# Expert gathers 3 to 5 join the sharing of rows, six row slots, and a new order of the late weight tiles

## The diff under test

Gathers 3 to 5 become owners too, for rows of gathers 6 to 31; 29 gathers are in the search for pairs, not 26. Their second tokens' gates are gathered in one go after gather 6 and its wait, and `mates_weighted` of 3, 4 and 5 runs after the dots of gather 5. There are six slots; the sixth is the area `yt`, which holds tables of the pair search until the search has ended, so gather 5 waits for that. Half of the coded tables of the first half are made by GpSimd, not ScalarE. The last gather's v product goes by column halves into two banks of its own, and what follows it (sum, transposition, gain) by halves too. Gate tile 7 is now late as well; the late order is the projection halves, then gate tiles 7 to 15; the first three wait for the use of gather 28, the rest for that of gather 30. The second projection tile is multiplied before the last gather, and gate tiles 0 to 6 are taken in an order that lets the first half start early.

```diff
-EARLY = 8
+EARLY = 7
-SLOTS = 5
+SLOTS = 6
+OWNER_FROM = 3
-JOINED = PICKS - PLAIN
-FIRST_HALF = PK - PLAIN
-OWNERS = OWNER_END - PLAIN
+JOINED = PICKS - OWNER_FROM
+FIRST_HALF = PK - OWNER_FROM
+CODED = FIRST_HALF // 2
+OWNERS = OWNER_END - OWNER_FROM
-TILES += [("gate", k) for k in range(KC)]
+TILES += [("gate", k) for k in range(EARLY)]
 TILES += [("proj", k) for k in (1, 2)]
+TILES += [("gate", k) for k in range(EARLY, KC)]
+GATE_ORDER = sorted(range(KC), key=lambda k: (k >= EARLY, k % 4 // 2 if k < EARLY else 0, k))
-LATE = [("gate", k) for k in range(EARLY, KC)] + [("proj", 1), ("proj", 2)]
+LATE = [("proj", 1), ("proj", 2)] + [("gate", k) for k in range(EARLY, KC)]
-    return PLAIN <= n < OWNER_END
+    return OWNER_FROM <= n < OWNER_END
+def gated_with_row(n):
+    return owner(n) and n >= PLAIN
...
-    areas += [cut(ytreg, j * D, D) for j in range(2)]
-    freed = [PICKED[pick_slot(LATE_FROM - 3 + j // 2)][:, j % 2 * D:(j % 2 + 1) * D] for j in range(len(LATE) - 3)]
-    areas += freed[:-1] + [freed[-1][:, j * D // 2:(j + 1) * D // 2] for j in range(2)]
+    freed = [PICKED[pick_slot(PICKS - SLOTS + j // 2)][:, j % 2 * D:(j % 2 + 1) * D] for j in range(len(LATE) - 1)]
+    areas += [freed[0][:, j * D // 2:(j + 1) * D // 2] for j in range(2)] + freed[1:]
...
-                    sp.wait_ge(v_used, LATE_FROM)
-                if (kind, k) == LATE[-2]:
+                    sp.wait_ge(v_used, LATE_FROM - 1)
+                if (kind, k) == LATE[3]:
                     sp.wait_ge(v_used, LATE_FROM + 1)
...
             for n in range(PICKS - 1):
+                if n == SLOTS - 1:
+                    pool.wait_ge(seen_ready, 4)
+                    js = slice(CODED, FIRST_HALF)
+                    nc.gpsimd.tensor_tensor(SEEN[:, js, 1, :], SEEN[:, js, 0, :], CODEC[:, js].unsqueeze(2).broadcast_to([P, FIRST_HALF - CODED, PN]),
+                                            ALU.mult).then_inc(plan_set, 1)
+                    pool.wait_ge(found_ready, JOINED)
                 if n == PLAIN:
                     pool.wait_ge(skip_ready, 1)
                 if n >= SLOTS:
                     pool.wait_ge(v_used, n - SLOTS + 1)
                 gather(n)
                 if n == PLAIN:
                     pool.wait_ge(gidx_ready, 1)
                     pool.wait_ge(table_stored, 16)
-                if owner(n):
+                    for m in range(OWNER_FROM, PLAIN):
+                        gather_gates(m)
+                if gated_with_row(n):
                     gather_gates(n)
...
             choose_rows()
+            choose_mates()
             dot(2)
-            choose_mates()
-            for g in range(3, PICKS):
-                if g == KEPT_FROM:
-                    dve.wait_ge(u2_used, OWNERS)
+            name_mates()
+            for g in range(OWNER_FROM, PICKS):
+                if OWNER_FROM < g < PLAIN:
+                    dve.wait_ge(u2_used, g - OWNER_FROM)
                 dot(g)
                 if owner(g):
                     mates_dot(g)
+                if g == PLAIN - 1:
+                    for m in range(OWNER_FROM, PLAIN):
+                        mates_weighted(m)
+                elif owner(g) and g >= PLAIN:
                     mates_weighted(g)
...
                 if g == PICKS - 1:
                     first = tile("proj", 0)
...
+                    for j in range(2):
+                        project_half(tile("proj", 1 + j), 1, j).then_inc(tile_used, 1)
                     keep_awake(WARM)
...
+                if g == PICKS - 1:
+                    for j in range(2):
+                        for b in range(B4):
+                            ins = mm(blocks(LASTBANK[j], b, BW // 2), DG[:, g, :], PICKED[pick_slot(g)][:, D + BW * b:D + BW * (b + 1)][:, HALF[j]],
+                                     start=True, stop=True)
+                        ins.then_inc(v_used, 1)
...
-            for k in range(KC):
-                project(tile("gate", k), OWNT[:, chunk(k), :], 3, k == 0, k == KC - 1).then_inc(tile_used, 1)
-
-            for j in range(2):
-                project_half(tile("proj", 1 + j), 1, j).then_inc(tile_used, 1)
+            for n, k in enumerate(GATE_ORDER):
+                pe.wait_ge(h3t_ready, k % 4 // 2 + 1)
+                project(tile("gate", k), OWNT[:, chunk(k), :], 3, n == 0, n == KC - 1).then_inc(tile_used, 1)
```

More of the change, by code:

```diff
@@ L146, in owner @@
 def owner(n):
-    return PLAIN <= n < OWNER_END
+    return OWNER_FROM <= n < OWNER_END
+def gated_with_row(n):
+    return owner(n) and n >= PLAIN
 def landings(n):
-    return sum(1 + owner(m) for m in range(n % SLOTS, n + 1, SLOTS))
+    return sum(1 + gated_with_row(m) for m in range(n % SLOTS, n + 1, SLOTS))
 def layer_kernel(nc, d, out, gate_table):
@@ L225, in layer_kernel @@
     GAINF = stage[0:1, 3 * D:4 * D]
-    PICKED = [cut(later, 2 * j * D, 2 * D) for j in range(3)] + [cut(stage, 2 * j * D, 2 * D) for j in range(2)]
+    PICKED = [cut(later, 2 * j * D, 2 * D) for j in range(3)] + [cut(stage, 2 * j * D, 2 * D) for j in range(2)] + [cut(ytreg, 0, 2 * D)]
     def pick_slot(n):
@@ L317, in layer_kernel @@
     SEEN = cut_half(ytreg, 0, JOINED, 2, PN)
[L318 to L323, removed]
+    IDENTH = cut_half(COS, 4 * PN, P)
+    WHOT, WHOHOT = cut(work, 3072, 2, P), cut_half(work, 3072 + 2 * P, OWNERS, Q)
+    JUNK = cut(ring[:, RING_POS["query", KC - 1] % RING, :], 0, D)
     FIRSTH = cut_half(ring[:, RING_POS["query", KC - 1] % RING, :], 0, JOINED, PN)
@@ L346, in layer_kernel @@
     PROJBANK = (0, 5)
-    WARMBANK = 6
+    LASTBANK = (7, 6)
+    H3BANK = (2, 4)
+    WARMBANK = 1
     SEENBANK = 5
-    TURNBANK = (6, 7, 0, 1, 2, 3, 6)
-    LOOKBANK = (0, 1, 2, 3, 6, 7, 0)
+    TURNBANK = (6, 7, 0, 1, 2, 3, 6, 7)
+    LOOKBANK = (0, 1, 2, 3, 6, 7, 0, 1)
     WHOBANK = (6, 7)
@@ L395, in layer_kernel @@
     who_ready, who_mm, whot_ready, x2_mm, u2_used = (sem(n) for n in ("who_ready", "who_mm", "whot_ready", "x2_mm", "u2_used"))
-    gated, owned, gelu2_ready = (sem(n) for n in ("gated", "owned", "gelu2_ready"))
+    folded, gelu2_ready, first_gates = (sem(n) for n in ("folded", "gelu2_ready", "first_gates"))
     def x_bank(t, f):
@@ L484, in gather_gates @@
             def gather_gates(n):
-                j = n - PLAIN
+                j = n - OWNER_FROM
+                landed = picked[pick_slot(n)] if gated_with_row(n) else first_gates
                 nc.gpsimd.indirect_dma_start(MATEG[:, j:j + 1], None, gate_table,
                                              bass.IndirectOffsetOnAxis(ap=GIDX[:, j:j + 1], axis=0),
-                                             bounds_check=last_gate, oob_is_err=False).then_inc(picked[pick_slot(n)], 16)
+                                             bounds_check=last_gate, oob_is_err=False).then_inc(landed, 16)
             def inv_sqrt(dst, var, wait, ready):
@@ L736, in gelu @@
                 if g == 0:
-                    act.wait_ge(gated, 1)
-                if g == PLAIN:
-                    act.wait_ge(owned, 1)
+                    act.wait_ge(folded, 1)
+                if g == OWNER_FROM:
+                    act.wait_ge(folded, 2)
                 act.wait_ge(gelu_ready, g + 1)
@@ L757, in _ @@
             one_hots(SEEN[:, :, 0, :], 1)
-            for j in range(FIRST_HALF):
+            for j in range(CODED):
                 coded(j)
@@ L1071, in dot, with fold_gates @@
                     dve.wait_ge(u_used, g)
-                nc.vector.scalar_tensor_tensor(out=JUNK if SPARED_FROM <= g < KEPT_FROM else row, in0=row, scalar=1.0, in1=HN2R,
+                nc.vector.scalar_tensor_tensor(out=JUNK if g >= SPARED_FROM else row, in0=row, scalar=1.0, in1=HN2R,
                                                op0=ALU.mult, op1=ALU.mult, accum_out=COEF[:, 0, g, 0:1]).then_inc(u_used, 1)
-            def fold_gates(tiles, gates, ready):
+            def fold_gates(tiles, gates):
                 n = tiles.stop - tiles.start
                 nc.vector.tensor_tensor(DG[:, tiles, :], FOLD.unsqueeze(1).broadcast_to([P, n, Q]),
-                                        gates.unsqueeze(2).broadcast_to([P, n, Q]), ALU.mult).then_inc(ready, 1)
+                                        gates.unsqueeze(2).broadcast_to([P, n, Q]), ALU.mult).then_inc(folded, 1)
             def find_pairs():
@@ L1172, in _ @@
                     mates_dot(g)
+                if g == PLAIN - 1:
+                    for m in range(OWNER_FROM, PLAIN):
+                        mates_weighted(m)
+                elif owner(g) and g >= PLAIN:
                     mates_weighted(g)
-            dve.wait_ge(v_used, PICKS)
-            nc.vector.tensor_tensor(H[:, :], H[:, :], ps[PEERBANK][:, :], ALU.add).then_inc(h3_ready, 1)
-            gple_own = GPLE.rearrange("p (i b) -> p i b", i=4).unsqueeze(3).broadcast_to([P, 4, B4, Q])
-            dve.wait_ge(h3_tr, 1)
-            nc.vector.tensor_tensor(OWNT[:, :, :].rearrange("p (i b) q -> p i b q", i=4),
```

(74 more changed lines are left out.)

38 lines of the change are left out of this document (20 added, 18 removed).

## What the kernel has to compute

```python
h = h + concat([mixerA, mixerB]) @ w_out                 # attention stages, before the change's reach
x = rms_norm(h, norm_ffn)
qv = (x @ w_query).reshape(B, T, 8, 2, 128)              # 8 heads
# per head: top 16 of s1 and s2, of their 256 sums the top 16 -> expert number and softmax gate g
u_sel, v_sel = expert_u[expert], expert_v[expert]        # 16384 experts x 2048, float32
act = gelu(einsum('btd,bthkd->bthk', x, u_sel))
h = h + einsum('bthk,bthkd->btd', g * act, v_sel)        # the expert stage
gate = sigmoid(rms_norm(h, norm_ple) @ ple_gate)         # 2048 x 2048
h = h + gate * (p @ ple_proj)                            # 256 x 2048
```

## Baseline

| | |
|---|---|
| time before, median of 3 | 543.79 us (543.16 to 544.6) |
| profiled execution, its own time | 547.84 us |
| its span | 546.2 us (slowest core; others from 539.5) |
| busy share PE, DVE, ACT, POOL | 73%, 47%, 24%, 30% |
| HBM read, over the span | 181.81 MB, 333 GB/s |
| chain that ended last | PE 47%, DMA 30%, DVE 9%, issue 9% |

### Profiler output for the unedited kernel

The page is one execution under the profiler, slowest core; times in us unless marked ns, Lnnn a source line. Parts: engine busy times, 40 slices in busy tenths (PEclk is TensorE's granted clock), DMA queues, the critical chain, the costliest instruction groups (busy, mean ns, idle before and its releaser), DMA issues.

```text
span 546.2 us, 8583 instructions; the slowest of 8 cores (539.5 to 546.2 us)
## 1 busy us (share of the span) xinstructions
PE 398.0 (73%) x2984; PEld 234.6 (43%) x2984; DVE 255.6 (47%) x467; ACT 133.2 (24%) x346; POOL 164.9 (30%) x148
## 2 busy tenths in 40 slices
PE   3889999998999999997766206544666675753794
PEld 2667878786699895682100103310111111100330
DVE  2620430144165384210000478957788888975301
ACT  3532334424132341211010169111111111111010
POOL 1765665472044572000000030363323423222000
PEclk9888888878988888989665557755565665575597
DMA  8999999999959999999999999999999999999895
GB/s 228 333 336 339 337 340 330 327 333 337 315 202 315 336 337 337 349 344 323 340 343 347 343 342 346 324 344 341 340 343 343 346 338 344 342 341 334 278 319 192
DMA packets 22395, 177.87 MB, mean 326 GB/s; under 512 B 3634, under 2 KB 4178, under 8 KB 4738
## 3 DMA queue, kind: packets, MB, share of 16 engines
q1 hardware_dynamic: 16962, 114.97, 62.7%
q0 software_dynamic: 5392, 62.36, 33.2%
HBM read 181.81 MB, written 0.28 MB: 333 GB/s over the span
## 4 chain that ended last, share of the span: by engine, by line
PE 47%; DMA 30%; DVE 9%; issue 9%; ACT 2%; POOL 2%; DVEq 0%; SPq 0%; ACTq 0%; POOLq 0%
DMA subkeys<-gate_table,own_t 14%; PE banks0to L1273 7%; PE banks0to L1206 7%; PE banks0to L1277 6%; PE banks0to L1274 6%; DMA ring<-in_w_query 6%; DMA later<-in_w_proj 5%; PE banks0to L1330 5%; DMA later<-in_uv,expert_index 3%; DMA stage<-in_xtok 2%; PE bank L1569 2%; PE banks0to L1357 2%; PE bank L1289 1%; DVE yt L1072 1%; PE bank L1357 1%
## 5 line engine op out<-in xcount | busy, mean ns | idle before, releaser
L526 POOL TENSOR_TENSOR w_lo<-ring,w_hi 128x512 fp32r<-128x512 f32 x64 | 85.4, 1353 | 63.6 <-ACT w_hi L570 63.0
L1273 PE MATMUL banks0to<-x_hi,w_hi 128*128 128x256 f32 x256 | 73.1, 313 | 2.6 <-DVE x_lo L410 2.6
L1274 PE MATMUL banks0to<-x_lo,w_hi 128*128 128x256 f32 x256 | 71.2, 306 | 0.0
L1544 PE MATMUL banks0to<-hn,yt 32*128 32x512 f32 x160 | 36.4, 989 | 43.5 <-DVE yt L1144 43.0
L1206 PE MATMUL banks0to<-ring,own_t 128*32 128x512 f32 x384 | 57.9, 734 | 12.1 <-DMA ring<-in_w_query 9.4
L480 POOL DMA_INDIRECT later<-in_uv,expert_index x19 | 22.3, 1172 | 134.6 <-PE bank L1569 72.6
L570 ACT ACTIVATE w_hi<-ring 128x512 fp32r<-128x512 f32 (+1 forms) x68 | 41.1, 620 | 76.2 <-PE banks0to L1277 49.7
L1273 PEld LDWEIGHTS banks0to<-x_hi,w_hi 128*128 128x128 f32 x256 | 56.5, 221 | 6.7 <-issue 6.7
L1274 PEld LDWEIGHTS banks0to<-x_lo,w_hi 128*128 128x128 f32 x256 | 56.5, 221 | 0.0
L1569 PE MATMUL bank<-later,work 128*32 128x512 f32 x160 | 34.7, 961 | 17.5 <-ACT work L741 13.5
L1277 PE MATMUL banks0to<-x_hi,w_lo 128*128 128x256 f32 x256 | 45.3, 305 | 0.9 <-POOL w_lo L526 0.9
(11 more groups left out here) (291 smaller groups left out, 554.7 us busy)
## 6 DMA issues: line engine op xcount, KB each, us to landing
ring<-in_w_k SPq DMA_DIRECT2D x16, 1024.0 KB, 14.9
ring<-in_w_q SPq DMA_DIRECT2D x16, 1024.0 KB, 17.4
ring<-in_w_query SPq DMA_DIRECT2D x13, 1024.0 KB, 24.6
ring<-in_w_v SPq DMA_DIRECT2D x12, 1024.0 KB, 11.0
ring<-in_w_out SPq DMA_DIRECT2D x11, 1024.0 KB, 19.0
ring<-in_w_idx SPq DMA_DIRECT2D x8, 1040.0 KB, 22.7
ring<-in_w_gate SPq DMA_DIRECT2D x8, 1024.0 KB, 33.1
stage<-in_w_gate SPq DMA_DIRECT2D x4, 1024.0 KB, 23.1
```

Of the source, the lines that this page charges most:

```text
L526: nc.gpsimd.tensor_tensor(low, w, high.bitcast(F32), ALU.subtract).then_inc(lo_ready, 1)
L1273: mm(dst, WH[:, u, c], XH[:, k, :], start=k == 0, stop=False)
L1274: mm(dst, WH[:, u, c], XL[:, k, :], start=False, stop=False)
L1544: ins = mm(ps[b], WHOT[own, j % 2, :], HN[own, :], start=True, stop=True)
```

## Forecast, written ahead of the run

The prediction took the kernel to be bound by memory, with the DMA engines fully busy where the change acts. Its sum was 543.8 - 2.9 - 1.0 + 0.8, about 540.8 us, with a range of 537.6 to 543.8 us.

## Timing with the edit

The edit cost 0.68% of the run time.

The change makes the kernel slower: 547.38 us (median of 10, 546.24 to 548.37) against 543.43 us before (median of 10, 541.98 to 545.5), a ratio of 1.0068 with a 95% interval of 1.0052 to 1.0084, 3.95 us. I had predicted 540.8 us.

What follows compares the result with a forecast made beforehand.

Steps and rivals of the forecast that it cites:

- a sigmoid and one product: At the end, a gate tile lands last, so sigmoid (0.84 us for both halves) and product follow it: 0.8 us more.
- bytes decide: Where the change acts, DMA engines are fully busy at 345 GB/s, so bytes set the time unless a queue runs dry.
- the saved bytes: In the gathers, 29 in the pair search skip 60 more rows: 1.0 MB, 2.9 us less at 345 GB/s.
- into idle time of VectorE, so no cost: In the expert stage, three second-token products with weighting, some 8.5 us, fit where VectorE idles: nothing added.
- The rival: Slots 3 to 5 held for gates delay gather 9; another gap before the last eight tiles; 546 us. Slower by over 0.3%: 0.12.
- the second gap: Near the end, the second stop before the last eight tiles opens a DMA gap; with gather 9's delay, 5 us together.
- The gap before the late tiles: Between 500 and 510 us about 2 us were lost; three late tiles leaving two gathers earlier win 1 us back.

## Afterwards

### Why the prediction was wrong

The kernel became slower through two costs of about 2 us each, one priced too low and one not priced: a gate tile as the last load, with the longest chain of work behind it, and gate tile 7 taken out of a stretch in which the DMA engines had nothing else to load. (The mean span of a core, used below, is the time from its first to its last instruction, mean over the dies on which all four cores had a mean clock of 0.77 or more, against another kernel on the same chip; it is steadier than the time of the slowest core.) With both taken back, the mean span of a core fell by 4.7 us (4.2 to 5.2), to 2.4 us below that of the kernel before. The rest of the change, then, gained 2.4 us, where the prediction had 3.0 us for the whole.

**First cost: what stands behind the last landing.** The prediction knew that a gate tile would now come last instead of a projection half, but priced it at 0.8 us: a sigmoid and one product. It is 2.4 us with this order alone, 2.7 us in the whole change. In the changed kernel 7.0 us pass from the last weight byte to the end, in the kernel before 4.2 us (4.5 us on another chip). With this order of the late tiles alone put into the kernel before, it became slower by a ratio of 1.0059 (1.0022 to 1.0096), 2.0 us in the mean span of a core (1.6 to 2.4), and its last stretch went from 4.5 to 6.9 us; with the order alone taken back in the changed kernel the stretch was 4.8 us. Left out of the sum were two things. The gate product of the last tile itself stands behind the landing: it takes 1.93 us on most cores at the lower clock, where the projection half took 1.08. On the core whose timeline the prediction read it took 1.06 us, at the higher clock; on six of the seven others it took 1.93 to 1.94 us before as well. And with the projection last, the sigmoid ran while the last 512 KB landed, and the product and sum of the first half ran beside the last projection product; now both halves come after the gate product.

**Second cost, a term that the sum did not have: gate tile 7.** The prediction counted it among the late loads, but gave no price to taking it out of the early ones, since "bytes decide". That holds only where the queue is full. Before the first expert numbers exist, the queue has nothing but early tiles; with one fewer it ran dry, 2.4 us of idle DMA time around the first gather instead of 0.6, and its 1 MB came back at the end, where the engines are busy. With that tile early again, and the rest of the change kept, the idle time was 0.4 us; with that tile alone made late in the kernel before, it was 2.2 us. The time keeps it: the tile made late in the kernel before (gate tile 15, too, then waits for one gather more) cost 2.0 us in the mean span of a core (1.3 to 2.7), and the tile made early again in the changed kernel brought that span from 2.4 to 0.8 us above the kernel before. The ratios of the slowest core's time, 1.0019 (0.9977 to 1.0061) and 1.0031 (0.999 to 1.0072), are too wide to show it.

**Right in size, half of it lost: the saved bytes.** Sharing from gather 3 on was predicted to save 1.0 MB, 2.9 us; it saved 1.07 MB (62.36 to 61.29). The time from the first gather to the last weight byte did not fall (221.5 us before, 221.8 after): the idle time around the first gather and the stall of the next paragraph took it.

**Wrong: second-token products "into idle time of VectorE, so no cost".** The prediction took the idle time from the middle of the expert stage. The added products of gathers 3 to 5 run at its start, and there VectorE became the engine that all wait for: busy 14.21 of 15 us from 352 to 367 us, for 7.27 us before, with six passes of 2.29 us one behind the other. The slots of gathers 3 to 5 stay taken until the weighting behind the last of them, so gather 9 went out 57.6 us after the first gather, not 45.2, GpSimd waited 8.8 us for it, and DMA ran thin: 2.5 us short of full rate from 25 to 90 us after the first gather, against 0.2 us before (2.4 to 2.7 against 1.0 to 1.4 on other chips). The prediction had this stall as a rival, but through another wait, the landing of the second tokens' gates; they had landed by 364.4 us, when VectorE worked on until 367.0 us. Without sharing in gathers 3 to 5 a core's mean span was 4.0 us above the kernel before (3.5 to 4.3), with it 2.4 us: the stall takes about half of the saving, not all of it. The rival gave 546 us, near the 547.4 us measured, but by luck: its two gaps were to cost 5 us; the stall cost 1.5 to 2.3 us and the second gap, before the last eight tiles, did not grow.

**The gap before the late tiles.** Predicted was 1 us back from sending three late loads (two projection halves and one gate tile, 2 MB) out two gathers earlier; that is so for the projection only, the first late load went out one gather earlier. On the first chip the stretch from 185 to 200 us after the first gather runs 1.2 us less short of full rate (2.7 to 1.5 us); on two other chips there is no difference between the changed kernel (2.1) and the kernel before (2.0 us): at most as predicted. The DMA share from 500 to 510 us stayed at 0.73 (0.77 before). The projection halves landed 9.8 us after issue, although 1 MB takes 3 us, as gathers 30 and 31 were in flight too. The Trainium skill ("DMA: Bandwidth & Descriptors", Queues, rings and completion order) says that each DMA engine goes round its queues packet by packet; the trace agrees in so far as loads on another queue than the gathers' took 9.8 us for 3 us of bytes.

**The sum again.** The prediction's own sum comes to 540.7 us, not 540.8. Measured from the first gather to the last weight byte: saved bytes -3.1, dry queue +2.6 (1.3 to 3.9 us short of full rate in the 35 us around the first gather), stall +2.3, late gap -1.2: +0.6 us, where 0.3 was measured; and +2.7 behind it. The mean core took 228.8 us from its first gather to its end, for 225.7 before. As its first gather came 0.7 us earlier, its whole span rose by 2.4 us in the two traces (540.15 to 542.54 us), as it did on another chip (1.8 to 2.9). The time, that of the slowest core, grew by 3.95 us; why the slowest core lost 1.6 us more than the mean is not shown. What the six slots, the column halves of the last gather and the work moved from ScalarE to GpSimd are worth was not measured apart.

### What to carry to other kernels

Where loads bound the kernel, order the last of them by the work that stands behind each: what needs the longest chain (product, sigmoid, product, sum) is loaded first, and the piece with the shortest, cut in halves, last. A byte costs little where the queue would else run dry and its full price where it is full; so before moving a load, look up the DMA share in the stage that it leaves. And whether an engine has idle time is read in the stage in which the extra work runs, not in the middle of the kernel: work that holds a buffer delays the load that waits for it.

### What the runs showed of the hardware

The stages of the traces were steadier than the times: from the last weight byte to the end, the five traces with a gate tile last gave 6.9 to 7.0 us, on four chips, and the five with the projection last 4.0 to 4.8 us, while single times on three of the chips ran from 549 to 562 us. Most of that scatter goes with the clock: the executions of the kernel before in which every core had a mean clock of at least 0.77 took 549.5 to 551.9 us, with a median of 550.6 us on each of the three. I had not expected chips to differ by that much for the kernel before (543.4 us on the first chip); ratios are only taken on one chip.
